# Attention and index scores as products over 64 rows, one head on each half of the array

**Trace summary.** The page is one execution under the profiler, slowest core; times in us unless marked ns, Lnnn a source line. Parts: engine busy times, 40 slices in busy tenths (PEclk is TensorE's granted clock), DMA queues, the critical chain, the costliest instruction groups (busy, mean ns, idle before and its releaser), DMA issues.

```text
span 1587.7 us, 22513 instructions
## 1 busy us (share of the span) xinstructions
PE 1449.7 (91%) x8621; PEld 808.5 (51%) x8683; DVE 625.4 (39%) x1257; ACT 325.2 (20%) x681; POOL 189.8 (12%) x257
## 2 busy tenths in 40 slices
PE   6999999599999989999899899996999998999996
PEld 5644654455545544554445676453554554544453
DVE  3488422433333333333324465123334323332333
ACT  1230420012111111111211365100212111211120
POOL 2424200100000000000003400001000000000000
PEclk9999999799999999999999999997999999999999
DMA  8210351689999999999900230537799999999995
GB/s 317 89 40 0 111 210 43 257 332 376 416 417 418 415 417 416 417 415 417 405 29 1 98 119 1 218 121 290 289 415 417 416 415 417 417 416 415 417 418 205
DMA packets 98535, 455.07 MB, mean 287 GB/s; under 512 B 18320, under 2 KB 19376, under 8 KB 65712
## 3 DMA queue, kind: packets, MB, share of 16 engines
q1 hardware_dynamic: 93360, 437.54, 68.5%
q0 software_dynamic: 5120, 16.78, 2.8%
HBM read 448.01 MB, written 6.29 MB: 286 GB/s over the span
## 4 chain that ended last, share of the span: by engine, by line
PE 86%; DVE 5%; issue 4%; POOL 2%; DMA 1%; ACT 1%; SPq 0%; DVEq 0%; POOLq 0%; ACTq 0%
PE ps L1365 29%; PE ps L1423 15%; PE ps L1112 12%; PE ps L1387 9%; PE ps L1189 5%; PE ps L1125 4%; PE ps L1342 2%; PE ps L1148 2%; PE ps L1135 2%; DVE x_res L997 2%; PE ps L1375 1%; PE ps L1102 1%; PE ps L1307 1%; POOL head_ss L445 1%; POOL ring L459 1%
## 5 line engine op out<-in xcount | busy, mean ns | idle before, releaser
L1365 PE MATMUL ps<-ring,buf 128*64 128x256 f32 x3904 | 451.1, 384 | 1.7 <-DVE buf L971 1.7
L1365 PEld LDWEIGHTS ps<-ring,buf 128*64 128x64 f32 x3904 | 283.0, 138 | 155.5 <-issue 37.4
L1423 PE MATMUL ps<-ring,buf 128*64 128x512 f32 x1024 | 236.6, 616 | 42.8 <-issue 42.6
L1112 PE MATMUL ps<-w_mix,buf 128*128 128x512 f32 (+3 forms) x704 | 248.3, 513 | 0.0
L1387 PE MATMUL ps<-buf 128*128 128x512 bf16 x706 | 176.0, 382 | 19.5 <-issue 9.5
L1112 PEld LDWEIGHTS ps<-w_mix,buf 128*128 128x128 f32 x704 | 133.7, 192 | 109.0 <-issue 91.2
L997 DVE TENSOR_TENSOR x_res<-x_res,ps 128x512 f32<-128x512 f32 x256 | 170.8, 687 | 39.5 <-PE ps L1387 38.4
L1423 PEld LDWEIGHTS ps<-ring,buf 128*64 128x64 f32 x1024 | 83.5, 141 | 173.8 <-issue 172.8
L981 DVE TENSOR_TENSOR buf<-buf,ps 128x256 f32<-128x256 f32 x64 | 26.9, 421 | 316.3 <-PE ps L1365 316.3
L1387 PEld LDWEIGHTS ps<-buf 128*128 128x128 bf16 x768 | 60.4, 98 | 123.5 <-DVE x_res L997 48.6
L1011 DVE SCALAR_TENSOR_TENSOR buf<-ps,gate_now,buf 128x512 f32<-128x512 f32 x64 | 48.0, 751 | 184.8 <-ACT buf L704 184.8
(11 more groups left out here) (153 smaller groups left out, 1079.0 us busy)
## 6 DMA issues: line engine op xcount, KB each, us to landing
ring<-in_w_down_dram SPq DMA_DIRECT2D x64, 2048.0 KB, 19.2
ring<-in_w_up_dram SPq DMA_DIRECT2D x62, 2048.0 KB, 24.2
ring<-in_w_gate_dram SPq DMA_DIRECT2D x60, 2048.0 KB, 23.9
w_mix<-in_w_out_dram SPq DMA_DIRECT2D x2, 4096.0 KB, 13.1
w_mix<-in_w_gate_dram SPq DMA_DIRECT2D x4, 2048.0 KB, 13.1
ring<-in_w_in_dram SPq DMA_DIRECT2D x1, 6144.0 KB, 25.5
w_mix<-in_w_in_dram SPq DMA_DIRECT2D x3, 2048.0 KB, 25.0
xn_dram<-buf SPq DMA_DIRECT2D x8, 512.0 KB, 2.6
```

The lines of the kernel that those rows point to most:

```text
L1112: last = T.matmul(out, src[:, c, cols], w[:, c, lo:hi], start=c == 0, stop=c == CHUNKS - 1)
L1365: last = T.matmul(ps[CAP * hf:CAP * hf + CAP, 1 + part, 0:256], x_c, w[:, c, 256 * hf:256 * hf + 256], start=c == 0, stop=c == CHUNKS - 1)
L1423: last = T.matmul(ps[CAP * u:CAP * u + CAP, 4 + hf, :], h_c, w[u][:, c, 512 * hf:512 * hf + 512], start=c == 0, stop=c == 3)
```

**Old kernel.**

| | before |
|---|---|
| time, median of 3 runs (lowest to highest) | 1589.18 us (1588.46 to 1590.95) |
| the profiled execution's own time | 1589.52 us |
| its span in the trace | 1587.7 us |
| mean granted TensorE clock | 0.975 of full speed |
| TensorE busy | 1449.7 us, 91% of the span |
| VectorE, ScalarE, GpSimd busy | 625.4, 325.2, 189.8 us |
| TensorE share of the chain that ended last | 86% |
| attention scores (L1125), on TensorE | 65.1 us busy in 192 instructions, 3.8% of the chain |
| attention of layer 0, 170 to 217 us | TensorE 44.36, VectorE 25.15, ScalarE 27.96 us busy |
| attention of layer 1, 908 to 1000 us | TensorE 89.16, VectorE 51.15, ScalarE 57.44 us busy |

**Task.**

```python
# layer 0, index scores: 4 heads of 64, one shared key head
rel = jax.nn.relu(jnp.einsum('bqhd,bsd->bqhs', iqb, ikf) * IDX_DIM ** -0.5)
score = jnp.einsum('bqhs,bqh->bqs', rel, iwb)
...
# layer 0, attention: 8 query heads of 64, one shared key head
logits = jnp.einsum('bqhd,bqjd->bqhj', qb, ks).astype(jnp.float32) * hd ** -0.5
...
# layer 1, attention: 16 query heads of 64, 4 key heads
logits = jnp.einsum('bqkgd,bqjkd->bqkgj', qb, ks).astype(jnp.float32) * hd ** -0.5
```

**Patch.** The keys are kept once, with the even head's feature rows on partitions 0 to 63 and the odd head's on 64 to 127; the zeroed halves, the fills that wrote them and the semaphore that told of them are gone. Keys leave PSUM in one ScalarE copy over 128 partitions where there were two over 64. Each score product takes 64 rows of queries and keys: rows 0 to 63 for the even head, 64 to 127 for the odd one. The output banks and the order of the products stay.

```diff
-        kT0 = part(scratch, 10640, 1, 2, TOKENS)
+        kT0 = part(scratch, 10640, 1, TOKENS)
-        idx_kT = part(scratch, 3072, 1, 2, TOKENS)
+        idx_kT = part(scratch, 3072, 1, TOKENS)
...
-        kT1 = part(scratch, 4096, DIL_KV, 2, TOKENS)
+        kT1 = part(scratch, 4096, DIL_KV, TOKENS)
...
             def keys_out(kT, t, src):
 
-                src = src.rearrange("p (c n) -> p c n", n=PARTS)
-                cols = slice(PARTS * t, PARTS * t + PARTS)
-                A.activation(kT[0:HEAD, :, 0, cols], src[0:HEAD], ACT.Copy)
-                return A.activation(kT[HEAD:, :, 1, cols], src[HEAD:], ACT.Copy)
+                return A.activation(kT[:, :, PARTS * t:PARTS * t + PARTS], src.rearrange("p (c n) -> p c n", n=PARTS), ACT.Copy)
...
-            def zero_halves(m, *keys):
-
-                for kT in keys:
-                    V.memset(kT[HEAD:, :, 0, :], 0.0)
-                    last = V.memset(kT[0:HEAD, :, 1, :], 0.0)
-                last.then_inc(m.zeros_done, 1)
...
-                zero_halves(m, idx_kT, kT0)
...
-                zero_halves(m, kT1)
...
-                            T.matmul(ps[:, 2 * (n % 2) + u, 0:PARTS * (t + 1)], qT[:, pair, PARTS * t:PARTS * t + PARTS],
-                                     kT[:, kv_of(2 * pair), u, 0:PARTS * (t + 1)], start=True, stop=True).then_inc(m.s_ps, 1)
+                            rows = slice(HEAD * u, HEAD * u + HEAD)
+                            T.matmul(ps[:, 2 * (n % 2) + u, 0:PARTS * (t + 1)], qT[rows, pair, PARTS * t:PARTS * t + PARTS],
+                                     kT[rows, kv_of(2 * pair), 0:PARTS * (t + 1)], start=True, stop=True).then_inc(m.s_ps, 1)
...
-                pe.wait_ge(m.zeros_done, m.base["zeros_done"] + 1)
...
-                        T.matmul(ps[:, hd, 0:PARTS * (t + 1)], idx_qT[:, hd // 2, PARTS * t:PARTS * t + PARTS], idx_kT[:, 0, hd % 2, 0:PARTS * (t + 1)],
+                        rows = slice(HEAD * (hd % 2), HEAD * (hd % 2) + HEAD)
+                        T.matmul(ps[:, hd, 0:PARTS * (t + 1)], idx_qT[rows, hd // 2, PARTS * t:PARTS * t + PARTS], idx_kT[rows, 0, 0:PARTS * (t + 1)],
                                  start=True, stop=True).then_inc(m.rel_ps, 1)
...
-                pe.wait_ge(m.zeros_done, m.base["zeros_done"] + 1)
```

More of the change, by code:

```diff
@@ L272, in trunk @@
                              head_ss_done=TILES, head_rstd_done=TILES, normed=TILES, sin_done=TILES, rot_done=TILES, qkT_ps=2 * TILES,
-                             qkT_done=2 * TILES, in_over=1, out_over=1, zeros_done=1, tables_done=1, s_ps=2 * pairs0, masked_done=2 * pairs0,
+                             qkT_done=2 * TILES, in_over=1, out_over=1, tables_done=1, s_ps=2 * pairs0, masked_done=2 * pairs0,
                              exp_done=2 * pairs0, pT_ps=2 * pairs0, pT_dve=pairs0, pT_act=pairs0, pv_done=pairs0,
```

**After the run.** Change in run time: -0.87%.

The changed kernel takes 1575.94 us (median of 4, 1573.97 to 1579.30) against 1588.88 us before (median of 4 as well, one run more than the 1589.18 us above): a ratio of 0.9913, 95% interval 0.9901 to 0.9925, or 13 us less. The profiled execution took 1576.37 us, its span is 1574.6 us, and its mean granted TensorE clock is 0.968 of full speed, where it was 0.975.

The account below looks back on a forecast made before the run. Where the change acts, TensorE was taken to bound the kernel. Attention -5, index scores -2.5, fills and key copy -4.6 summed to -12 us, giving 1577 us, range 1564 to 1586.

Parts of the forecast that it names:

- a lone pair takes three streams instead of four: Attention scores: array halves overlap in order, saving 0.43 us per pair at 512 keys, about 12.8 us in all.
- The price of the extra change of array shape: Attention, between scores and transposes: one more shape change per pair, 0.15 to 0.19 us, some 8 us over 48 pairs.
- the forecast of -5 for the attention: Attention's net: about 12.8 us saved by overlapped score streams, less some 8 us for shape changes.
- Index scores: -2.5 forecast: Index scores, 7.74 us on the chain: halves overlap better, limited by ScalarE and VectorE emptying banks to about -2.5 us.
- Fills and key copy: -4.6 forecast: Layer 1: two zero fills with issue gap go, 4 us; one half-width key copy ahead of attention goes, 0.6 us.
- That the experts' weight streams start earlier with these stages: Experts, behind the changed stages: their weight streams start behind these stages and move with them; no separate size given.
- The way to a slower time: Score products: halves run one after the other, 48 pairs lose 12 us against 5 saved, 1596 us; slower overall 0.09.

**Why the prediction was right on the time, and which of its steps failed.**

Forecast were 1577 us and a gain of 12; 1575.94 and a gain of 13 came. That the two lie so close is luck: by rows at full clock the attention's products were worth some 16.6 us net where 5 was forecast, and most of that excess was lost again, 7 to 8 us in the attentions and 2.4 us at the change of layers, both with the clock at half for longer, and 1 us in the index scores.

**The main cause** of the gain is that the two heads' score products run at the same time, one on each half of the array. At 512 keys the four instructions of a pair take 1.06 us instead of 1.91. With a wait that puts the second head behind the first, one head alone takes 1.07 us and the kernel 1634.25 us. With the 64-row products as the only change, and the zero fills and double key copies kept, the kernel still took 1578.50 us against 1589.08 before. The removed zero fills of the key copies, 4.4 us on the chain of layer 1 with the gap between them, are the second cause.

**The step that failed: "a lone pair takes three streams instead of four".** A pair of heads, two instructions each, took the time of two. The forecast had the two halves of the array run at the same time but in order, with only the first head's second instruction beside the second head's first; the trace has instructions start in twos, two near 968.8 us and two near 969.3. So at 512 keys 0.85 us went instead of 0.43, at 384 keys 0.65 instead of 0.32, at 256 keys 0.43 instead of 0.21. The Trainium skill, "TensorE: Matmul & The Clock Gate", section "Part 3: Packing small matmuls — row/col tiling", says that products in different row groups of the array run concurrently, and that a weight load overlaps a running product only where the row groups differ. The trace agrees with the first. With the second it agrees only in part: no load for the full-row transposes goes until the score streams end, but all four loads of a pair go within 0.30 us, so by the records each head's second load goes beside its own first product, which runs in the same rows, and before the change full-row loads were hidden under full-row products.

**The price of the extra change of array shape was right.** 0.15 to 0.19 us per pair was forecast for going from 64 rows back to all rows; at 512 keys the transposes went from 0.87 to 1.02 us, at 384 keys from 0.66 to 0.81, with their first load (0.14 us) no longer hidden. At 256 keys it was up to 0.24 us. By the Trainium skill, "TensorEngine Tiling (Array Packing)", section "Key Properties", a change of tiling mode drains the engine; the load side's 0.76 us of idleness before the transposes agrees with that. How much of the price is the change and how much the exposed load was not measured apart.

**What the forecast left out: the clock.** Net of that price a pair saves 0.70 us at 512 keys, 0.49 at 384 and about 0.19 at 256: 12 pairs of each make 16.6 us, by rows at full clock and without the pairs at 128 keys. The attentions of layers 0 and 1 became only 1.35 and 7.99 us shorter, 9.3 together, 0.6 of it the key copy. In layer 0 the granted clock now sits at 0.5 for some 10 us at the start of the attention, where it had stayed at 1.0; in layer 1 for 17 us instead of 7. With the first query tile's products over all 128 rows again, the other pairs on 64 and the fills kept, the clock stayed at 1.0 in layer 0 and came back after 7 us in layer 1, the attentions were 5.33 and 10.71 us shorter than before (16.0, close to the 16.6), and the kernel took 1573.68 us. So an estimated 7 us of the attention's gain went to the clock, and the forecast of -5 for the attention met -8.7.

**Index scores: -2.5 forecast, -1.46 measured** (7.74 to 6.28 us). That the engines that empty the banks would limit it was right: 2.5 us of the idle time of the loads for the 64-row products, in seven waits, ends with ScalarE, where it was 0.2 us in one before. How much of the missing 1 us is these waits was not measured apart.

**Fills and key copy: -4.6 forecast, -5.0 measured.** The stretch of fills and tables in layer 1 went from 5.90 to 1.48 us, with the issue gap ahead of the fills gone too; with the fills put back, it was 5.90 us again. The last key copy went from 1.18 to 0.60 us.

**That the experts' weight streams start earlier with these stages held** in layer 0 (the attention ended 2.91 us earlier, the last expert's products 2.90 us earlier) and after layer 1 (586.80 to 586.60 us). But 2.4 us were lost between layer 0's attention and the fills of layer 1. Around the change of layers the granted clock was 0.74 over 26 us against 0.87 before; in the kernel with the 64-row products alone it was 0.87, and the way from layer 0's attention to the fills was 1.85 us shorter. Why the clock was lower there stays open.

**The way to a slower time**, that the halves run one after the other, is what the kernel with the extra wait had to do: it was slower than before by 45 us (1634.25 us), far over the 7 us that the forecast gave this way. The wait itself costs there too: two heads in order took 2.30 us at 512 keys, against 1.91 before. The rest fits the clock, which was half from 171 to 209 us and from 919 to 956 us, around the start of each attention.

**What to carry to other kernels.**

Two products of 64 rows side by side, one on each half of the array with a PSUM bank each, took the time of one here (1.06 and 1.07 us), so two heads of 64 should be priced as two streams instead of four; add the weight load behind them that is no longer hidden. Then look at the granted clock where TensorE starts after a pause: denser packing left TensorE busy and at half clock for 10 us here, and keeping the first, short products over all rows brought back 4.8 us in the kernel that kept its fills. Full rows there without the other fills and copies were not run. A fill or copy that is small beside its engine's idle time can still stand on the chain, as the 4.4 us of zero fills did.

**What the runs showed of the hardware.**

- Two 64-row products started at the same recorded moment and wrote two PSUM banks: 1.06 us for both heads, 1.07 us for one alone.
- A full-row weight load did not pass 64-row products in flight: 0.76 us idle, then the load; before, behind full-row products, it was hidden.
- At the start of layer 0's attention the granted clock was 0.50 with TensorE busy for 10.00 of 10 us on 64-row products, and 1.00 with 9.28 of 10 us where the 128-key pairs were over all rows; in layer 1 it came back after 17 and 7 us.
